# A mixture-of-experts stage whose tokens reach their expert slots through DRAM instead of by products with one-hot matrices, and whose experts run in order of size

### What is the reference?

```python
def moe_ffn(x, router_w, wg, wu, wd):
    logits = (x @ router_w).astype(jnp.float32)
    top_val, top_idx = lax.top_k(logits, TOP_K)
    w = jax.nn.softmax(top_val, axis=-1)
    gate = jnp.sum(jax.nn.one_hot(top_idx, N_EXPERTS, dtype=jnp.float32) * w[..., None], axis=-2).astype(x.dtype)
    y = jnp.zeros_like(x)
    for e in range(N_EXPERTS):
        y = y + gate[..., e:e + 1] * swiglu(x, wg[e], wu[e], wd[e])
    return y
```

### Which lines change?

High and low words of a token now stand side by side in one row of 1024 words (`tok_`). When `row_index` is there, POOL writes the four tiles of 128 rows by indirect DMAs to a new tensor in DRAM, `expert_slots`, twice, once for each of a token's two experts: 8 scatters. Slots that no token takes are blank, which needs 8 more fills in layer 0. For the places 2 to 7 SP loads the rows of the next expert (`load_rows`), after chunk 3 of the expert ahead, into what was `xT`. TensorE turns them with 16-bit transposes (`turn_rows`), in chunks 2, 4, 6 and 8 of the expert ahead, four blocks of 128 features a time, and ScalarE copies 4 blocks at once (`rows_turned`). The gather by products stays for the places 0 and 1, and the one-hot matrices with it. The places now go from most to fewest slots: 184, 168, 144, 144, 128, 128, 112, 112 (140 and 124 rounded up). At the end POOL also waits until the last rows are turned, since `xT` takes the fetched results.

```diff
--- before.py
+++ after.py
@@ -54,8 +54,8 @@
 
 
 
-BY_RANK = [184, 168, 144, 140, 128, 124, 112, 112]
-RANK_AT = [0, 7, 1, 6, 2, 5, 3, 4]
+BY_RANK = [184, 168, 144, 144, 128, 128, 112, 112]
+RANK_AT = [0, 1, 2, 3, 4, 5, 6, 7]
 CAPS = [BY_RANK[r] for r in RANK_AT]
 CAPM = max(CAPS)
 CAPB = max(CAPM, CAP)
@@ -318,8 +318,8 @@
         perm, cmp3 = (room(NE * NE).rearrange("p (r e) -> p r e", r=NE) for _ in range(2))
         cmp1 = room(TT * NE * NE).rearrange("p (i e j) -> p i e j", i=TT, e=NE)
         cmp2 = room(TT * NE * NE).rearrange("p (i e j) -> p i e j", i=TT, e=NE)
-        tok_h = room16(TT * DM, BF16).rearrange("p (i d) -> p i d", i=TT)
-        tok_l = room16(TT * DM).rearrange("p (i d) -> p i d", i=TT)
+        tok_ = room(TT * DM).rearrange("p (i d) -> p i d", i=TT)
+        tok_h, tok_l = tok_[:, :, 0:DM // 2].bitcast(BF16), tok_[:, :, DM // 2:].bitcast(F16)
         assert used[0] <= sq_at, (used[0], sq_at)
 
 
@@ -340,6 +340,8 @@
         xtok = [v[:, i * DM:(i + 1) * DM] for v in (hh_, hl_) for i in range(2)]
         first_row = [xT_[:, i * DM:(i + 1) * DM] for i in range(TT)]
         second_row = [arena[:, i * DM:(i + 1) * DM] for i in range(TT)]
+        slot_rows = [xT_[:, s * 2 * DM:(s + 1) * 2 * DM].rearrange("p (h d) -> p h d", h=2) for s in range(2)]
+        slots_dram = nc.dram_tensor("expert_slots", [NE * YROWS, DM], F32, kind="Internal").ap()
         results_dram = nc.dram_tensor("expert_results", [NE * YROWS, DM], F32, kind="Internal").ap()
 
         total, rms_row, rstd_row, gate_first, gate_second, key_first, key_second = (
@@ -559,6 +561,18 @@
 
             return 2 if n == 0 else 1
 
+        SLOT_CHUNKS, SLOT_STEPS = 4, 4
+
+        def slot_step(n, f):
+
+
+            j = f // 2 - 1
+            return j if n >= 1 and n + 1 < NE and f % 2 == 0 and 0 <= j < SLOT_STEPS else None
+
+        def rows_loaded(n):
+
+            return ready(f"wstage{n % WS}", "slots", n)
+
         def experts_pe(pe, product):
 
             def gather(n, j, b, cap):
@@ -571,6 +585,20 @@
                         mm = pe.matmul(b[:, h * cap:(h + 1) * cap], (tok_h, tok_l)[j % 2][:, i, k * P:(k + 1) * P],
                                        hot[:, i, 0:cap], start=(i == 0), stop=(i == TT - 1))
                 mm.then_inc(M["gather_mm"], 1)
+
+            def turn_rows(n, j):
+
+                if j == 0:
+                    pe.wait_ge(*rows_loaded(n))
+                cap, part, k0 = CAPS[n], j // 2, SLOT_CHUNKS * (j % 2)
+                dtype, unit = ((BF16, identb), (F16, identh))[part]
+                b = bank[6][:, :].bitcast(dtype)
+                for k in range(k0, k0 + SLOT_CHUNKS):
+                    for h, w in row_halves(cap):
+                        a = (k - k0) * cap + h * P
+                        rows = slot_rows[n % 2][0:w, h, part * DM // 2:(part + 1) * DM // 2].bitcast(dtype)
+                        mm = pe.transpose(b[:, a:a + w], rows[:, k * P:(k + 1) * P], unit[0:w, 0:w])
+                mm.then_inc(M["gather_mm"], KC // SLOT_STEPS)
 
             def gate_or_up(g, b, w, slot, cap):
                 xh, xl_ = wide(xg_h[slot], cap), wide(xg_l[slot], cap)
@@ -668,9 +696,13 @@
                     up_stream(G)
                     down_stream(G - 1)
                 j = f - gather_from(n)
-                if 0 <= j < KC and n + 1 < NE:
+                if 0 <= j < KC and n == 0:
                     pe.wait_ge(M["gathered"], (n + 1) * KC + j)
                     gather(n + 1, j, bank[6], CAPS[n + 1])
+                j = slot_step(n, f)
+                if j is not None:
+                    pe.wait_ge(M["gathered"], (n + 1) * KC + j * (KC // SLOT_STEPS))
+                    turn_rows(n + 1, j)
                 if n >= 1 and not by_rows(n - 1) and 2 <= f < 2 + len(turns(CAPS[n - 1])):
                     j = f - 2
                     if j == 0:
@@ -737,6 +769,13 @@
                 act.wait_ge(M["gather_mm"], n * KC + j + 1)
                 act.copy((xg_h, xg_l)[j % 2][slot][:, k * cap:(k + 2) * cap],
                          b[:, 0:2 * cap]).then_inc(M["gathered"], 1)
+
+            def rows_turned(n, j):
+                cap, part, k0 = CAPS[n], j // 2, SLOT_CHUNKS * (j % 2)
+                act.wait_ge(M["gather_mm"], n * KC + (j + 1) * (KC // SLOT_STEPS))
+                act.copy((xg_h, xg_l)[part][n % 2][:, k0 * cap:(k0 + SLOT_CHUNKS) * cap],
+                         bank[6][:, :].bitcast((BF16, F16)[part])[:, 0:SLOT_CHUNKS * cap]
+                         ).then_inc(M["gathered"], KC // SLOT_STEPS)
 
             def silu(slot, b, cap):
                 act.activation(esg[:, slot, 0:cap], b[:, 0:cap], ACT.Silu,
@@ -793,8 +832,11 @@
                         for j in range(4):
                             result(j, CAPS[n - 1])
                 j = f - gather_from(n)
-                if 0 <= j < KC and n + 1 < NE:
+                if 0 <= j < KC and n == 0:
                     gathered(n + 1, j, bank[6], (n + 1) % 2, CAPS[n + 1])
+                j = slot_step(n, f)
+                if j is not None:
+                    rows_turned(n + 1, j)
                 if n >= 1 and not by_rows(n - 1) and 2 <= f < 2 + len(turns(CAPS[n - 1])):
                     j = f - 2
                     if j == 0 and n >= 2:
@@ -901,16 +943,13 @@
                 if G == 0:
                     dve.wait_ge(M["gather_mm"], KC)
                     one_hot_rank(1)
-                if f == FC - 2 and n + 2 < NE:
-
-                    dve.wait_ge(M["gather_mm"], (n + 2) * KC)
-                    one_hot_rank(n + 2)
                 if G == 2 * LEAD:
                     places()
             dve.wait_ge(M["down_mm"], FC + NG)
             dve.wait_ge(M["stored"], STORED[NE - 1])
             dve.tensor_scalar(ystage[0:CAPS[NE - 1], 0, T:], bank[3][0:CAPS[NE - 1], :], 1.0 / (SW * SX), None,
                               ALU.mult).then_inc(M["turned_last"], 1)
+            dve.sem_inc(M["hot"], (NE - 2) * TT)
             over = dve.value_load(flag[0:1, 0:1])
             with dve.If(over > 0):
                 shifted = dve.tensor_tensor(posm, posm, caps.unsqueeze(1).broadcast_to([P, TT, NE]), ALU.subtract)
@@ -945,6 +984,18 @@
                     a = n * YROWS + h * P
                     sp.dma_start(results_dram[a:a + w, :], ystage[0:w, h, :]).then_inc(M["stored"], 16)
 
+            def load_rows(n):
+
+
+                sp.wait_ge(*ready("blank", "slotted"))
+                sp.wait_ge(M["xt"], 2 * TT)
+                if n >= 4:
+                    sp.wait_ge(M["gather_mm"], (n - 1) * KC)
+                for h, w in row_halves(CAPS[n]):
+                    a = n * YROWS + h * P
+                    sp.dma_start(slot_rows[n % 2][0:w, h, :],
+                                 slots_dram[a:a + w, :]).then_inc(*signal(f"wstage{n % WS}", "slots", n, by=16))
+
             def chunk_of(expert, f):
                 return io["ew"][bass.ds(expert * FC + f, 1)].rearrange("a p n -> p (a n)")
 
@@ -964,6 +1015,8 @@
                     sp.dma_start(ew[:, G % ES, :], chunk_of(expert, f)).then_inc(ew_loaded[G % ES], 16)
                 if f == 1 and n >= 2:
                     store(n - 2)
+                if f == 3 and n + 1 >= 2 and n + 1 < NE:
+                    load_rows(n + 1)
             store(NE - 2)
             sp.wait_ge(M["stored"], STORED[NE - 1])
             sp.wait_ge(*ready("flag"))
@@ -2143,6 +2196,12 @@
                         n = min(16, blank.shape[1] - a)
                         pool.dma_start(blank[:, a:a + n, :], iota[:, 0:256].unsqueeze(1).broadcast_to([P, n, 256])
                                        ).then_inc(*signal("blank", by=16))
+                    for e in range(2, NE):
+                        rows = slots_dram[e * YROWS:e * YROWS + CAPS[e], :].rearrange("r (a n) -> r a n", n=256)
+                        for a in range(0, CAPS[e], P):
+                            w = min(CAPS[e] - a, P)
+                            pool.dma_start(rows[a:a + w], iota[0:w, 0:256].unsqueeze(1)
+                                           .broadcast_to([w, DM // 256, 256])).then_inc(*signal("blank", by=16))
                 pool.wait_ge(*ready("lru_out", l, LC - 1))
                 early_squares((l, "ffn"), lambda k: ready("x_mixed", l, k))
                 if l == 1:
@@ -2151,7 +2210,16 @@
                     pool.tensor_copy(onesb, ones[:, :]).then_inc(*signal("counters"))
 
             pool.wait_ge(*ready("rows"))
+            pool.wait_ge(*ready("blank"))
+            for i in range(TT):
+                pool.wait_ge(*ready("tok_h", i))
+                pool.wait_ge(*ready("tok_l", i))
+                for at in (0, TT):
+                    pool.indirect_dma_start(slots_dram, bass.IndirectOffsetOnAxis(
+                        ap=row_index[:, at + i:at + i + 1], axis=0), tok_[:, i, :], None
+                        ).then_inc(*signal("blank", "slotted", by=16))
             pool.wait_ge(M["all_stored"], 1)
+            pool.wait_ge(M["gather_mm"], NE * KC)
```

### What does the profiler show before the change?

One profiled execution on the slowest core, in us unless ns is written; L12 is line 12 of the kernel. 1 busy time (PEld: TensorE's weight loads), 2 busy tenths in 40 slices (PEclk: granted clock), 3 DMA queues, 4 the chain that ended last, 5 costly groups with the idle time before them and its releaser, 6 DMA issues.

```text
span 1432.0 us, 25657 instructions
## 1 busy us (share of the span) xinstructions
PE 1345.4 (94%) x10679; PEld 836.2 (58%) x10738; DVE 952.6 (67%) x1568; ACT 692.6 (48%) x1066; POOL 108.6 (8%) x95
## 2 busy tenths in 40 slices
PE   5999899999999999999999899989999999999992
PEld 2346445444444444444357444459988988988971
DVE  6875897465531254215966786377788788888886
ACT  4435676234220233103355764157586576676672
POOL 0010400320000000030010100500000000000003
PEclk9999999999999999999999999999999999999996
DMA  5531582315320334003430000128689889989985
GB/s 196 194 98 30 187 295 92 133 59 205 134 89 0 132 132 161 0 0 121 154 104 16 30 1 1 60 115 334 239 323 359 299 320 367 335 330 348 340 295 192
DMA packets 36721, 244.13 MB, mean 170 GB/s; under 512 B 5160, under 2 KB 6184, under 8 KB 22144
## 3 DMA queue, kind: packets, MB, share of 16 engines
q1 hardware_dynamic: 29216, 216.21, 41.0%
q0 software_dynamic: 6816, 25.69, 5.5%
q10 hardware_dynamic: 576, 0.64, 0.1%
HBM read 214.38 MB, written 26.05 MB: 168 GB/s over the span
## 4 chain that ended last, share of the span: by engine, by line
PE 77%; DVE 13%; ACT 5%; issue 2%; DMA 2%; POOL 0%; SPq 0%; ACTq 0%; DVEq 0%
PE bank L1026 19%; PE bank L1027 18%; PE bank L1028 18%; DVE arena L852 4%; ACT arena L724 3%; PE bank L1229 3%; PE bank L1275 2%; PE bank L1245 2%; DVE bank L1917 2%; DVE arena L1940 1%; PE bank L571 1%; PE bank L401 1%; PE bank L606 1%; PE bank L605 1%; PE bank L607 1%
## 5 line engine op out<-in xcount | busy, mean ns | idle before, releaser
L852 DVE SCALAR_TENSOR_TENSOR arena<-arena 128x3072 f16<-128x3072 f32 x86 | 288.7, 3357 | 55.0 <-ACT arena L724 54.5
L724 ACT ACTIVATE arena<-arena 128x3072 f16<-128x3072 f32 x86 | 237.0, 2756 | 0.2
L1026 PE MATMUL bank<-arena 128*128 128x512 bf16 (+4 forms) x880 | 213.3, 262 | 5.4 <-DVE arena L852 2.0
L1027 PE MATMUL bank<-arena 128*128 128x512 f16 (+4 forms) x880 | 213.2, 261 | 0.0
L1028 PE MATMUL bank<-arena 128*128 128x184 bf16 (+4 forms) x870 | 209.4, 260 | 0.0
L1027 PE MATMUL bank<-hl,wring_hi 128*128 128x512 f16 x352 | 133.4, 379 | 2.0 <-DVE hl L1639 1.0
L1027 PE MATMUL bank<-hl,arena 128*128 128x512 f16 x352 | 133.4, 379 | 1.2 <-DVE hl L1639 1.1
L1026 PE MATMUL bank<-hh,arena 128*128 128x512 bf16 x350 | 132.7, 379 | 1.2
L1026 PE MATMUL bank<-hh,wring_hi 128*128 128x512 bf16 (+1 forms) x338 | 128.3, 380 | 0.7
L1028 PE MATMUL bank<-hh,wring_lo 128*128 128x512 bf16 x339 | 128.5, 379 | 0.0
L1028 PE MATMUL bank<-hh,arena 128*128 128x512 bf16 x332 | 125.8, 379 | 0.0
(11 more groups left out here) (304 smaller groups left out, 2664.5 us busy)
## 6 DMA issues: line engine op xcount, KB each, us to landing
arena<-in_ew SPq DMA_DIRECT2D x86, 1536.0 KB, 8.6
arena<-in_dw SPq DMA_DIRECT2D x22, 1536.0 KB, 6.7
wstage<-in_w_chunk SPq DMA_DIRECT2D x44, 512.0 KB, 3.7
expert_results<-iota POOLq DMA_DIRECT2D x9, 2048.0 KB, 21.2
arena<-in_cmp_w SPq DMA_DIRECT2D x2, 2048.0 KB, 9.4
arena<-in_w_tok SPq DMA_DIRECT2D x2, 1096.0 KB, 6.8
xT<-in_x SPq DMA_DIRECT2D x4, 512.0 KB, 6.9
arena<-in_ew SPq DMA_DIRECT2D x4, 512.0 KB, 5.6
```

Source lines behind the costliest of these rows:

```text
L724: act.activation(ew_hi_[:, G % EP, :], ew[:, G % ES, :], ACT.Copy, scale=SW).then_inc(M["hi_ready"], 1)
L852: dve.scalar_tensor_tensor(out=ew_lo_[:, G % EP, :], in0=ew[:, G % ES, :], scalar=SW, in1=ew_hi_[:, G % EP, :], op0=ALU.mult, op1=ALU.subt ...
L1026: pe.matmul(out, w_hi, x_hi, start=first, stop=False)
L1027: pe.matmul(out, w_hi, x_lo, start=False, stop=False)
```

### What were the times without the change?

| | us |
|---|---|
| three runs, median (lowest, highest) | 1435.86 (1433.15, 1436.96) |
| the profiled execution's own time | 1433.98 |
| its span | 1432.0 |
| TensorE busy in it | 1345.4 (94%) |
| VectorE busy | 952.6 (67%) |
| ScalarE busy | 692.6 (48%) |
| first silu of the expert stage to the last | 969.76 to 1404.59 |

### What was predicted before the run?

The prediction took the later of TensorE's pace and the weight loop as each expert step's bound. The stage went from 431.6 to 434.5 us, 2.9 longer: 1433.98 became 1436.9, plus 1.9 to the median, 1438.8; range 1432 to 1446.

### Did it help?

The kernel needs nearly the same time, 0.40% more.

| | median (lowest, highest) us | against before, 95% interval |
|---|---|---|
| before (9 runs) | 1435.59 (1433.15, 1437.45) | |
| the change (9 runs) | 1441.01 (1439.42, 1443.21) | 1.0040 (1.0031, 1.0049) |

The change makes the kernel 5.4 us, 0.4%, slower. The prediction was 1438.8, 2.9 us slower, with a range of 1432 to 1446 that holds the result. Its likeliest case, "within 0.3%", did not come: the time is just beyond it on the slow side.

A forecast was written before the change was run, and what follows sets the result against it.

The forecast's parts named there:

- within 0.3%: Whole kernel: time within about 4.3 us of the kernel before, given chance 0.55.
- The two paces: Expert steps: the later of TensorE's issued work and the two-step weight loop, 6.61 us plus gate and up products.
- The rival that TensorE bounds all: Rival A, whole kernel: TensorE's 11.7 us less work comes off the time, giving 1424.2; chance 0.08.
- The larger first gather: First expert: the gather that stays is for 168 slots, not 112, costing 1.5 us more.
- the U of place 1: End of the first expert: gate and up products of a 168-slot step, costing 1.2 us.
- The price of the transposes: Row transposes on TensorE: 128 at 0.055 us, 7.0 us in all, 16-row ones priced like full ones.
- The 3.2 us outside the rule: Expert stage before: 434.8 us measured against 431.6 computed; the difference was added to both kernels.
- the rule: Expert stage: silu starts at later of last silu + TensorE work + U, or silu before that + 6.61 + U.
- The order does harm by itself: Expert places: large after large stacks turns on TensorE's pace; turns of results cost the 168-slot expert 1.8 us.
- Rival B: Second expert: late scatters delay chunk 4 past its 1043 us issue edge; up to 6 us stall, 1444.8; chance 0.13.
- Rival C: Small experts loading rows: weight chunks land late behind rows and stores, 4.5 us, 1443.3; chance 0.12.
- Work costed at nothing: VectorE's comparisons, ScalarE's copies, POOL's blank fills, the kernel's end and SP's row loads: no time gained or lost.

The follow-up runs named there:

- Shortening the loop: The kernel before, gather kept; weight halves made in two pieces, gate and up waiting for the first only: 1420.88 against 1434.61 us, 0.9911.
- the kernel with full rows: The changed kernel with every row transpose made of all 128 rows, order of transposes kept: 1435.07 us against 1434.42 before, 1.0007.
- twice the scatters: The changed kernel with each tile also written to a tensor nobody reads: 1445.12 us against 1434.99 for the kernel before, 1.0068.
- that kernel: The changed kernel with transposes grouped by row count and gate and up waiting only for the first weight pieces: 1417.71 against 1434.61 us, 0.9886.
- with 124 rows: The fastest version (scatter, alternating places, grouped transposes, shortened weight loop) with 144 and 128 slots back at 140 and 124: 1414.78 us, 0.9851 of before.
- scatter alone: The changed kernel with the order of before, places 184, 112, 168, 112, 144, 128, 144, 128: 1433.13 against 1434.32 us, 0.9989.

### Why was the prediction right or wrong, point by point?

**The two paces: right.** Two steps of 128 slots take 9.27 us in the changed kernel, as in the earlier trace rows, and of 112 slots 8.94, where the prediction had 8.93. Shortening the loop, and it alone, brought 13.7 us. The rival that TensorE bounds all fell with the first result: its work in the stage shrank and the time grew.

**The larger first gather (1.5) and the U of place 1 (1.2): near.** Place 0 grew from 68.7 to 70.9 us, 2.2 where 2.7 were foreseen.

**The price of the transposes: wrong, and this is the term that was mis-sized.** I put 0.055 us on the 16-row transposes as on full ones, with 0.11 as the upper bound from float32. The pieces of 144 slots took 0.135 a transpose, over that bound, and 2.7 us were missing in each of two places. Neither a 16-row nor a 128-row transpose is slow in itself: four 128-row ones take 0.22 us, four 16-row ones 0.19 with the change behind them. The bound was drawn from rows in which every weight load had the same row count, and so left out what was new in the change. The Trainium skill's 81 ns (TensorE: Matmul & The Clock Gate, Back-to-back issue gap), weighed in the prediction, was not it either: equal blocks of 128 rows stay at 55 ns, mixed ones go to 135.

**The 3.2 us outside the rule, added to both kernels: wrong, the other way.** They were carried over without a reason. In the kernel with full rows, whose pieces cost what was predicted, the stage takes 435.1 us against 434.5 of the rule: 0.6 outside it. So that kernel is 0.7 us slower than before, where the prediction had 2.9. In the changed kernel itself the mixed pieces add 4.9 us to the rule, which makes 7.8 us slower; its stage was 6.9 longer and its median 5.4. What the 3.2 us of the kernel before are is left open. Part of the nearness of 1438.8 to 1441.0 is luck: two terms missed in opposite directions.

**The order does harm by itself: right, and larger than what the scatter brings.** The four turns of results of the 184-slot expert and the row transposes meet the 168-slot expert, which has no slack. Measured: order 7.3 us, slots 2.5, scatter 3.7 the other way: 6.1 together, against 5.4 for all at once.

**Rival B, scatters late: right not to take it, by less than I wrote.** SP waited until 1039.6 us and issued chunk 4 at 1040.6, with the edge at 1043; I had expected the scatters to end at 1021. Three of the eight issues took 3.3 to 3.9 us on POOL, as the earlier trace rows had warned with one of 3.23, and the last was issued at 1023.7. POOL's timeline, then VectorE's:

```profile
1009.66 3.33 POOL L2218 DMA_INDIRECT expert_slots<-arena,row_index  x1 [0.30 <-issue]
1013.29 3.89 POOL L2218 DMA_INDIRECT expert_slots<-arena,row_index  x1 [0.30 <-issue]
...
1020.04 3.38 POOL L2218 DMA_INDIRECT expert_slots<-arena,row_index  x1 [0.30 <-issue]
1023.73 1.04 POOL L2218 DMA_INDIRECT expert_slots<-arena,row_index  x1 [0.30 <-issue]
```

```profile
1008.79 3.35 DVE L894 SCALAR_TENSOR_TENSOR arena<-arena 128x3072 f16<-128x3072 f32 x1
...
1013.00 3.35 DVE L894 SCALAR_TENSOR_TENSOR arena<-arena 128x3072 f16<-128x3072 f32 x1
...
1019.22 3.36 DVE L894 SCALAR_TENSOR_TENSOR arena<-arena 128x3072 f16<-128x3072 f32 x1 [1.60 <-ACT arena L756]
```

The long issues are those that begin while VectorE makes a low half (L894), and each ends 0.8 us after it: 1012.99 after 1012.14, 1017.18 after 1016.35, 1023.42 after 1022.58. The 3.23 us row does the same (1401.49 after 1400.66), and so do all six long ones of the sixteen with twice the scatters. So the times bear out the prediction's reading of that row, that the issue waits for VectorE; what the two share is not shown. Issues that begin between two low halves take about 1 us, so it is three of eight and not all. That the wait ended at 1039.6, near the 1039 given for eight long ones, is chance: the last issue was over at 1024.8, and what followed were 14.9 us of landing in place of 5.4. From 1020 to 1030 us the core moved 426 GB/s, as in the second stretch of the earlier trace rows. Twice the scatters showed what lies beyond the edge: a chunk 7.4 us late makes the stage 6.8 longer.

**Rival C, weight queue: right not to take it.** In the changed kernel L756 never waits for a load. The rival begins to show at 4.1 us a step (11.0 us of waits, though that kernel still came out at 1417.7, under the 1424 set for a queue that bounds) and with 124 rows.

**Work costed at nothing:** fills, one-hots and ScalarE's copies did not show, as scatter alone, 1.2 us under before, tells for all of them together.

### What carries over to other kernels?

Ask of each step whether the engine that is busy, or a chain across engines that spans two steps, sets its length; test it by making only the chain shorter. Work taken off an engine is worth nothing in the steps that the chain bounds, and as much as is taken where it does not: so alternate large and small items, that the small ones' slack holds what is made for the large ones. The same saving can be worth 4 us before another limit is lifted and 13 after.

### What did the runs show of the hardware that was not expected?

Neighbouring 16-bit transposes whose stationary blocks change between 128 and 16 rows start 0.135 us apart on the mean, equal ones of 128 rows 0.055; a change between 128 and 112 rows, or of the moved columns alone, costs nothing. Why the one change costs so is left open. A load of 124 rows into SBUF delays the weight chunk behind it from 9 to as much as 18 us, one of 128 rows does not. Indirect writes of 128 rows of 4 KB each took about 1 us to issue, but 3.3 to 3.9 us when they began while VectorE made a low half, and then ended 0.8 us after it. A late chunk that left TensorE idle for most of 6 us was followed by 3 us at half the clock.
